# Second block's feed-forward: high and low activations side by side in one 512-column product

**Profile.** One profiled execution on the slowest core, in us unless ns is written; L12 is line 12 of the kernel. 1 busy time (PEld: TensorE's weight loads), 2 busy tenths in 40 slices (PEclk: granted clock), 3 DMA queues, 4 the chain that ended last, 5 costly groups with the idle time before them and its releaser, 6 DMA issues.

```text
span 1513.5 us, 29309 instructions
## 1 busy us (share of the span) xinstructions
PE 1481.1 (98%) x12148; PEld 1441.9 (95%) x12148; DVE 1085.0 (72%) x1931; ACT 783.4 (52%) x1370; POOL 63.3 (4%) x73
## 2 busy tenths in 40 slices
PE   8999999999999999999999999999999999999999
PEld 8888999999888999999999989999999999999999
DVE  8777788887777788788884577665569646766653
ACT  6555577435555487434555545444444554454442
POOL 0000000000000000000030030000003003100000
PEclk9999999999999999999999999999999999999999
DMA  8233389886234378887444444555434434454551
GB/s 327 80 142 121 142 308 341 325 335 259 101 113 167 140 265 328 325 341 271 165 161 149 168 143 151 197 179 195 173 144 158 168 141 167 139 194 170 194 184 67
DMA packets 42435, 296.56 MB, mean 196 GB/s; under 512 B 5056, under 2 KB 5312, under 8 KB 6848
## 3 DMA queue, kind: packets, MB, share of 16 engines
q1 hardware_dynamic: 41888, 294.67, 53.5%
q10 hardware_dynamic: 416, 0.02, 0.0%
HBM read 293.62 MB, written 1.05 MB: 195 GB/s over the span
## 4 chain that ended last, share of the span: by engine, by line
PE 74%; DVE 12%; DMA 6%; ACT 4%; issue 2%; POOL 1%; SPq 0%; DVEq 0%; ACTq 0%
PE acc L771 22%; PE acc L772 21%; PE acc L773 21%; DMA ring<-stream 6%; DVE wL L1688 5%; ACT wH L1333 2%; PE ps_t L898 1%; DVE ring L1678 1%; PE ps_s L885 1%; PE ps_o L908 1%; PE ps_o L907 1%; PE ps_s L883 1%; PE acc L972 1%; PE acc L867 1%; POOL region L2419 1%
## 5 line engine op out<-in xcount | busy, mean ns | idle before, releaser
L1688 DVE TENSOR_TENSOR wL<-ring,wH 128x1024 fp32r<-128x1024 f32 x444 | 548.5, 1242 | 276.8 <-ACT wH L1333 272.2
L771 PE MATMUL acc<-hH,wH 128*128 128x256 f32 x2240 | 648.0, 289 | 7.7 <-DVE wL L1688 3.2
L773 PE MATMUL acc<-hH,wL 128*128 128x256 f32 x2240 | 633.5, 283 | 0.0
L772 PE MATMUL acc<-hL,wH 128*128 128x256 f32 x2240 | 633.5, 283 | 0.0
L1333 ACT ACTIVATE wH<-ring 128x1024 fp32r<-128x1024 f32 x444 | 461.7, 1050 | 224.6 <-DMA ring<-stream 122.1
L771 PEld LDWEIGHTS acc<-hH,wH 128*128 128x128 f32 x2240 | 429.2, 192 | 14.0 <-issue 8.6
L772 PEld LDWEIGHTS acc<-hL,wH 128*128 128x128 f32 x2240 | 429.4, 192 | 3.5 <-issue 2.6
L773 PEld LDWEIGHTS acc<-hH,wL 128*128 128x128 f32 x2240 | 429.1, 192 | 0.0
L771 PE MATMUL acc<-aH,wH 128*128 128x256 f32 x864 | 245.4, 284 | 3.2 <-DVE wL L1688 3.2
L772 PE MATMUL acc<-aL,wH 128*128 128x256 f32 x864 | 244.5, 283 | 0.0
L773 PE MATMUL acc<-aH,wL 128*128 128x256 f32 x864 | 244.4, 283 | 0.0
(11 more groups left out here) (326 smaller groups left out, 1720.3 us busy)
## 6 DMA issues: line engine op xcount, KB each, us to landing
ring<-stream SPq DMA_DIRECT2D x276, 1024.0 KB, 4.9
cst<-consts SPq DMA_DIRECT2D x1, 1363.0 KB, 16.1
x<-xin SPq DMA_DIRECT2D x4, 256.0 KB, 3.7
out<-x SPq DMA_DIRECT2D x4, 256.0 KB, 4.2
onc<-once SPq DMA_DIRECT2D x1, 516.0 KB, 16.5
v1all<-vec SPq DMA_DIRECT2D x1, 355.0 KB, 8.9
v2all<-vec SPq DMA_DIRECT2D x1, 330.0 KB, 17.8
nv<-pos SPq DMA_DIRECT2D x1, 256.0 KB, 3.7
```

The lines of the kernel that those rows point to most:

```text
L771: pe.matmul(out, w[0], y[0], start=first, stop=False)
L772: pe.matmul(out, w[0], y[1], start=False, stop=False)
L773: return pe.matmul(out, w[1], y[0], start=False, stop=last)
L1688: TTN(wL[:, n % SPLIT, :], ring[:, g % RING, half * UNIT:(half + 1) * UNIT], wH[:, n % SPLIT, :].bitcast(F32), ALU.subtract).then_inc(lo_r ...
```

**Starting point.**

| | before |
|---|---|
| median of 3 runs | 1517.23 us |
| profiled execution | 1515.29 us, span 1513.5 us |
| TensorE matmul busy | 1481.1 us (98%) |
| VectorE busy | 1085.0 us (72%) |
| ScalarE busy | 783.4 us (52%) |
| DMA | 196 GB/s mean |
| granted TensorE clock | 1.00 of full speed |

**Task.**

```python
D_MODEL, SEQ, DEPTH = 1024, 256, 2
D_FF_2 = 2816

def hybrid_layer(x, ...):
    ...
    x = x + g1 * (merged @ w_out)
    h2 = rmsnorm(x, norm2_w) * (1 + sc2) + sh2
    x = x + g2 * ((jax.nn.silu(h2 @ w_gate) * (h2 @ w_up)) @ w_down)
    return x
```

**Patch.** The high and low activations of the feed-forward's inputs lie side by side in one tensor, 512 columns a chunk. Of the three matmuls two become one of 512 columns under the high weights; the third (low weights, high activations) adds to the first half of the bank as before. The two halves of a bank are added when it is drained: for gate and up ScalarE copies the second half to memory and VectorE adds the first half to it; for down VectorE adds each half to `x` in turn.

```diff
--- before.py
+++ after.py
@@ -428,8 +428,8 @@
 
         wH = sb("wH", [P, SPLIT, UNIT], F32R)
         wL = sb("wL", [P, SPLIT, UNIT], F32R)
-        hH = sb("hH", [P, KC, S], F32R)
-        hL = sb("hL", [P, KC, S], F32R)
+        hHL = sb("hHL", [P, KC, 2 * S], F32R)
+        hH, hL = hHL[:, :, 0:S], hHL[:, :, S:2 * S]
 
         BIG = 24 * S
         WORK = F1 * S * 2 - BIG
@@ -441,6 +441,7 @@
             return nc.alloc_sbuf_tensor_at(name, [P, k, S], F32R, offset=region_at + 4 * at)
 
         aH, aL = rounded("aH", 0, F1), rounded("aL", F1 * S, F1)
+        a2HL = nc.alloc_sbuf_tensor_at("a2HL", [P, F2, 2 * S], F32R, offset=region_at)
         big = region[:, 0:BIG].rearrange("p (c s) -> p c s", s=S)
         work = region[:, BIG:BIG + WORK]
         nv = sb("nv", [P, 2, S])
@@ -626,6 +627,7 @@
         yc_ready = sem("yc_ready")
         merged_ready = sem("merged_ready")
         a2_ready = sem("a2_ready")
+        glow_ready, gsum_ready, ulow_ready = sem("glow_ready"), sem("gsum_ready"), sem("ulow_ready")
         stored = sem("stored")
         dve_step, act_step, pool_step = sem("dve_step"), sem("act_step"), sem("pool_step")
 
@@ -670,6 +672,7 @@
         M2 = LAYERS * KC
         r4 = [nv[:, 0, :], nv[:, 1, :], ny[:, 0, :], ny[:, 1, :]]
         pair2 = [nt, rstd]
+        sums2 = [nt2[:, 1, :], rstd2[:, 1, :]]
 
         def ro_all(k):
 
@@ -772,6 +775,16 @@
                 pe.matmul(out, w[0], y[1], start=False, stop=False)
                 return pe.matmul(out, w[1], y[0], start=False, stop=last)
 
+            def wide_product(a, w, both, first, last):
+
+                high = lambda stop: pe.matmul(a[:, :], w[0], both, start=first, stop=stop)
+                low = lambda: pe.matmul(a[:, 0:S], w[1], both[:, 0:S], start=False, stop=False)
+                if last:
+                    low()
+                    return high(True)
+                high(False)
+                return low()
+
             def blocks(parts):
                 return [v.rearrange("p (c n) -> p c n", n=P) for v in parts]
 
@@ -826,7 +839,26 @@
                     last = split_product(a[:, 0:n], (hh, hl), (wh, wl), c == 0, c == KC - 1)
                 last.then_inc(acc_full, 1)
 
-            def down(kf, ready, base):
+            def project_wide(name):
+
+                wh, wl = blocks(next_unit())
+                a = open_acc(name)
+                for c in range(KC):
+                    last = wide_product(a, (wh[:, c, :], wl[:, c, :]), hHL[:, c, :], c == 0, c == KC - 1)
+                last.then_inc(acc_full, 1)
+
+            def wide_side_by_side(names, ready):
+
+                parts = [blocks(next_unit()) for _ in names]
+                banks = [open_acc(n) for n in names]
+                for c in range(KC):
+                    ready(c)
+                    for (wh, wl), a in zip(parts, banks):
+                        last = wide_product(a, (wh[:, c, :], wl[:, c, :]), hHL[:, c, :], c == 0, c == KC - 1)
+                        if c == KC - 1:
+                            last.then_inc(acc_full, 1)
+
+            def down(kf, ready, base, both=None):
                 wh = wl = None
                 for n in range(KC):
                     a = open_acc(f"dn{n}")
@@ -836,8 +868,11 @@
                             wh, wl = blocks(next_unit())
                         if n == 0:
                             pe.wait_ge(ready, state["layer"] * kf + (base + k + 1))
-                        last = split_product(a[:, 0:S], (wh[:, m % 8, :], wl[:, m % 8, :]), (aH[:, k, :], aL[:, k, :]),
-                                             k == 0, k == kf - 1)
+                        w = (wh[:, m % 8, :], wl[:, m % 8, :])
+                        if both is None:
+                            last = split_product(a[:, 0:S], w, (aH[:, k, :], aL[:, k, :]), k == 0, k == kf - 1)
+                        else:
+                            last = wide_product(a, w, both[:, k, :], k == 0, k == kf - 1)
                         if m % 8 == 7 and k < kf - 1:
                             last.then_inc(acc_full, 1)
                     last.then_inc(acc_full, 1)
@@ -1245,10 +1280,10 @@
                 sum_squares("ss2", norm2(L, 1))
                 kept_busy(14)
                 names = [f"{m}{n}" for n in range(F2) for m in ("gt", "up")]
-                project_side_by_side(names[:SIDE], normed(H2 + KC), hs)
+                wide_side_by_side(names[:SIDE], normed(H2 + KC))
                 for name in names[SIDE:]:
-                    project(name, hs)
-                down(F2, a2_ready, 0)
+                    project_wide(name)
+                down(F2, a2_ready, 0, a2HL)
 
         def psum_of(tn, name):
             return acc[tn.bank(name)]
@@ -1604,11 +1639,15 @@
                     if n >= 4:
 
                         act.wait_ge(a2_ready, L * F2 + (n - 3))
-                    act.activation(r4[n % 4], a[:, 0:S], ACT.Tanh, scale=0.5).then_inc(tanh_ready, 1)
+                    act.activation(tmp4[n % 4], a[:, S:2 * S], ACT.Copy).then_inc(glow_ready, 1)
+                    act.wait_ge(gsum_ready, L * F2 + (n + 1))
+                    act.activation(r4[n % 4], tmp4[n % 4], ACT.Tanh, scale=0.5).then_inc(tanh_ready, 1)
                     feed(60 + 2 * n + 1 + SPLIT)
+                    a = full(A2, f"up{n}", L)
+                    act.activation(sums2[n % 2], a[:, S:2 * S], ACT.Copy).then_inc(ulow_ready, 1)
+                    feed(60 + 2 * n + 2 + SPLIT)
                     act.wait_ge(aT_ready, L * F2 + (n + 1))
-                    act.activation(aH[:, n, :], pair2[n % 2], ACT.Copy).then_inc(a2H_ready, 1)
-                    feed(60 + 2 * n + 2 + SPLIT)
+                    act.activation(a2HL[:, n, 0:S], pair2[n % 2], ACT.Copy).then_inc(a2H_ready, 1)
                 warm_root()
                 down_squares(down_steps(F2), SU2, L * (2 * KC) + (X2 + KC), L < LAYERS - 1)
                 end_layer()
@@ -2346,23 +2385,30 @@
                 feed(52 + KC + SPLIT)
                 for n in range(F2):
 
+                    dve.wait_ge(glow_ready, L * F2 + (n + 1))
+                    g = psum_of(A2, f"gt{n}")
+                    TTN(tmp4[n % 4], g[:, 0:S], tmp4[n % 4], ALU.add).then_inc(gsum_ready, 1)
+                    dve.wait_ge(gsum_ready, L * F2 + (n + 1))
+                    dve.sem_inc(acc_drained[A2.bank(f"gt{n}")], 1)
+                    feed(60 + 2 * n + 1 + SPLIT)
                     dve.wait_ge(tanh_ready, L * F2 + (n + 1))
-                    g = psum_of(A2, f"gt{n}")
-                    STT(tmp4[n % 4], r4[n % 4], 1.0, g[:, 0:S], ALU.add, ALU.mult)\
-                        .then_inc(acc_drained[A2.bank(f"gt{n}")], 1)
-                    feed(60 + 2 * n + 1 + SPLIT)
-                    dve.wait_ge(acc_drained[A2.bank(f"gt{n}")], A2.drained(f"gt{n}", L))
-                    u = full(A2, f"up{n}", L)
-                    STT(pair2[n % 2], tmp4[n % 4], 0.5, u[:, 0:S], ALU.mult, ALU.mult).then_inc(aT_ready, 1)
-                    dve.wait_ge(aT_ready, L * F2 + (n + 1))
+                    link(STT(tmp4[n % 4], r4[n % 4], 1.0, tmp4[n % 4], ALU.add, ALU.mult))
+                    dve.wait_ge(ulow_ready, L * F2 + (n + 1))
+                    u = psum_of(A2, f"up{n}")
+                    link(TTN(sums2[n % 2], u[:, 0:S], sums2[n % 2], ALU.add))
                     dve.sem_inc(acc_drained[A2.bank(f"up{n}")], 1)
+                    STT(pair2[n % 2], tmp4[n % 4], 0.5, sums2[n % 2], ALU.mult, ALU.mult).then_inc(aT_ready, 1)
                     feed(60 + 2 * n + 2 + SPLIT)
                     dve.wait_ge(a2H_ready, L * F2 + (n + 1))
-                    rest_of(aL[:, n, :], pair2[n % 2], aH[:, n, :]).then_inc(a2_ready, 1)
+                    rest_of(a2HL[:, n, S:2 * S], pair2[n % 2], a2HL[:, n, 0:S]).then_inc(a2_ready, 1)
 
                 def evac(n):
                     a = full(A2, f"dn{n}", L)
-                    STT(x[:, n, :], a[:, 0:S], mod[:, 40 + n:41 + n], x[:, n, :], ALU.mult, ALU.add).then_inc(x_ready, 1)
+                    for half in (slice(S, 2 * S), slice(0, S)):
+                        last = STT(x[:, n, :], a[:, half], mod[:, 40 + n:41 + n], x[:, n, :], ALU.mult, ALU.add)
+                        if half.start:
+                            link(last)
+                    last.then_inc(x_ready, 1)
                     dve.wait_ge(x_ready, L * (2 * KC) + (X2 + KC + n + 1))
                     dve.sem_inc(acc_drained[A2.bank(f"dn{n}")], 1)
```

**Effect.** New time over old: 1.0043, so close to no change.

| | before | after |
|---|---|---|
| median | 1515.31 us (20 runs) | 1521.70 us (20 runs) |
| ratio, 95% interval | | 1.0043 [1.0033, 1.0053] |
| profiled span | 1513.5 us | 1517.8 us |
| TensorE matmul busy, count | 1481.1 us, 12148 | 1483.2 us, 11092 |
| share of TensorE in the chain that ended last (the work followed back from the last instruction) | 74% | 57% |

The kernel is slower by 0.43%, 6.4 us.

A forecast was written before the change was run, and what follows sets the result against it. The ScalarE-VectorE loop was to bound gate and up, TensorE down. Terms +2, +1.6, +2.5, +1 and -4.8 us made together +2 us: 1519 us, no measurable change, 8 in 10 within 1511 to 1528.

The forecast's parts named there:

- down, gain and wait together: Down stage: gain of 4.8 us over 352 triples, against +2.5 us where it waits for the last activations.
- drains at the layers' ends: End of each layer: the doubled last drain was put at +1 us.
- The loop of hand-overs: Gate and up: ScalarE and VectorE waiting on each other take 5.75 to 5.85 us a turn, against TensorE's 5.54.
- Gate and up would lose 3.6 us in all: Gate and up, both layers: +2 us on the 44 pairs and +1.6 us for VectorE's late start.
- a late start: Gate and up, both layers: first three products end together, so VectorE begins late and never catches up; +1.6 us.
- The gain per triple: TensorE: three matmuls made two with the same 768 columns; 0.346 us instead of 0.36, 0.0135 us saved in down.
- TensorE's own need in gate and up: Gate and up: what TensorE alone would need for a pair after the change, 5.54 us.
- The wait for the last activations: Start of down: it waits for the last activations from gate and up, put at +2.5 us.
- The rival, hand-overs of 0.1 us and a turn of 6.05 us: Gate and up: hand-overs and links of about 0.1 us instead of 0.04, kernel about 1531 us; slower had chance 0.38.

**Why the prediction was right in the mechanism and short on the size.**

The prediction was 1519 us, +2 us, "no measurable change"; measured was 1521.7 us, ratio 1.0043 [1.0033, 1.0053]. So the change can be measured: it is +6.4 us. That 1519 lies within 3 us of the measured time is in part luck, as it was counted from the 1517.2 us of three runs, where twenty runs put the kernel before at 1515.3 us. The main cause of the loss: in gate and up ScalarE and VectorE pass work to and fro in a fixed order, and one turn of that loop takes 5.83 us a pair, longer than the 5.76 us that TensorE needed before and than the 5.64 us it needs now. With ScalarE's next weight split moved ahead of its wait for VectorE's sum, and nothing else, the kernel took 1509.5 us, 0.9952 [0.9934, 0.9971] of the time before.

| us, both layers | forecast | measured |
|---|---|---|
| gate and up | +3.6 | +5.1 |
| down, gain and wait together | -2.3 | -0.1 |
| drains at the layers' ends | +1 | +1.3 |

1. **The loop of hand-overs would turn in 5.75 to 5.85 us and hold TensorE: right.** It took 5.83 us. The sum of durations along the order of waits gave the number, including hand-overs of 0.04 us. Averages would not have: VectorE was busy 71% of the time in this stage after the change, and idled 1.43 us of each turn behind ScalarE's tanh and split.

2. **Gate and up would lose 3.6 us in all: it was 5.1.** The 44 pairs of a gate and an up product were put at +2 us; 44 x (5.83 - 5.76) is 3.1. The turn came out in the upper part of its range: one linked wait on VectorE, where a semaphore is raised between two operations, took 0.15 us (1404.73 to 1404.88) and not 0.04. The remaining 2.0 us, put at 1.6 for a late start, show early in the stage: TensorE's weight loads wait there for 1.21 and 1.22 us in the two layers, where all later waits of the stage but one of 0.60 us are at most 0.33. The estimate had no term for the table that ScalarE loads for the tanh, 1.28 us. In the kernel before it ran while ScalarE waited for the bank; now it stands between the copy and the tanh, inside the first turn, which took 6.67 us. What it costs by itself was not tried.

3. **Down would keep a gain of 4.8 us less 2.5 for a wait: it kept nothing.** This is the step that was mis-sized: the gain was 2.9 us, and the wait took 2.8. The gain per triple (the three matmuls of a chunk, now two) was taken as 0.0135 us, on the reading that what a matmul of 256 columns takes beyond its columns (0.12 against 0.107 us at the granted full clock) is paid once a matmul, with the weight load, however many columns it has. That it goes with the weight load no run shows, and it is not paid just once: with only down changed, down took 61.8 us in place of 63.24, 1.43 us less a layer. There a matmul of 512 columns took 0.235 us from start to start, where its columns at that clock are 0.213, and the one of 256 took 0.117, so a triple is 0.352 us and the gain 0.008 us a triple. For the same reason TensorE's own need in gate and up, put at 5.54 us a pair, was 5.64. The wait for the last activations took 1.3 to 1.5 us a layer, and ate it: 63.11 and 63.27 us. That wait is the loop's lag again; with the split moved, down took 61.95 and 61.81 us.

   The Trainium skill, "TensorE: Matmul & The Clock Gate", section Back-to-back issue gap, gives 262 cycles for 256 columns and 518 for 512 as the isolated step, so nearly no fixed part. By it a triple would gain about 0.0025 us, an estimate from that page; the trace agrees that joining two matmuls saves little, but shows 0.008 us and longer steps (0.12 and 0.235 us).

4. **Adding the two halves when the last bank of a layer is drained would cost 1 us: about right,** 0.7 us between the layers and 0.6 us at the end.

5. **The rival, hand-overs of 0.1 us and a turn of 6.05 us, did not happen.** But for the one linked wait of 0.15 us, the trace after shows 0.04 us: from the end of VectorE's sum to the start of the tanh (1401.27 to 1401.31). The kernel was slower by the named mechanism at its expected speed, because the gain set against it was 0.6 of what was thought, and the wait in down then took it.

That TensorE's saving was worthless here is shown directly: with the 512-column matmul of gate and up cut into two of 256 again, and all copies and sums kept, gate and up took 129.29 and 129.55 us, where the changed kernel took 129.23 and 129.48.

TensorE's busy time hid all this: 98% in both kernels, 1481.1 us before and 1483.2 after, with 1056 matmuls fewer, as the records (0.28 us for 256 columns) are longer than the steps and cover the gaps. The Trainium skill, "Perfetto Trace Analysis", section Identifying the Most-Contended Engine, says that the busy share of matmuls is not a good measure of how close TensorE is to its peak, and that the busy share of the weight loads is one to use instead. The trace agrees in so far as, of TensorE's rows, only those of the weight loads show the idle 0.26 us that comes back with nearly every pair.

**What to carry to other kernels.**

When a change gives a drain one more hand-over between two engines that each work in a fixed order, add up the durations along the order of waits, and compare that turn with what the bounding engine needs after its gain; their shares of busy time don't tell. If the turn is longer, look first for work that stands behind a wait without needing it: moving one weight split ahead of the wait turned +0.43% into -0.48%. Look also for what runs only once, such as a table load, that the new order puts inside the turn. A saving on the bounding engine should be sized by a step of the new size where any trace has one, as what looks like a fixed part may not stay fixed.

**What the runs showed of the hardware that was not expected.**

With a weight load ahead of each, a float32r matmul of 512 columns takes 0.235 us from start to start and one of 256 takes 0.12 us, at a granted clock of 1.00: 256 columns more cost 0.115 us, where a cycle of 2.4 GHz each would be 0.107. In the kernel before, matmuls of 146 columns start every 0.11 us, so from 146 to 256 columns the step hardly grows, and from 256 to 512 it nearly doubles. This looks like a floor of about 0.11 us under a step, and not like a part that is added to every matmul; why, and why a column costs more than a cycle, was not tried and stays open.

Copies and sums that read half of a bank while TensorE goes on did not slow TensorE: with the split moved, its period was 5.64 us, 16 triples of 0.352 us, and 0.352 us is also what a triple took in down, where a bank is drained only once in 22 triples.
